# A first transfer moved to another engine's queue, and more dummy products ahead of the first real one

### Which function is being tuned?

```python
def rms_norm(x, g):
    xf = x.astype(jnp.float32)
    y = xf * lax.rsqrt(jnp.mean(xf * xf, axis=-1, keepdims=True) + NORM_EPS)
    return (y * g.astype(jnp.float32)).astype(x.dtype)
...
    for layer in range(DEPTH):
        xn = rms_norm(h, pre_norm_g[layer])
        mem_n = rms_norm(mem, mem_norm_g[layer])
        if layer < N_A_LAYERS:
            z = jnp.einsum('bsd,de->bse', xn, a_w_in[layer])
            q_pre, f_pre, i_in, g_main, mq, g_mem = split_cols(z, A_IN_SPLITS)
            o_main = hgrn2_mixer(q_pre, f_pre, i_in, lb_all[layer], a_out_norm_g[layer])
            o_main = o_main * jax.nn.silu(g_main)
            o_mem = memory_attention(mq, mem_n, w_mem_kv[layer]) * jax.nn.silu(g_mem)
            y = jnp.einsum('bse,ed->bsd', jnp.concatenate([o_main, o_mem], axis=-1), a_w_out[layer])
        ...
        h = h + rms_norm(y, post_norm_g[layer])
```

### Which lines change?

The transfer of the norm's weights leaves ScalarE's queue and becomes the second one on SyncE's, between the first x and the first weights. TensorE has nine more dummy products of the same kind: four after a wait for the landing of the norm's weights, five after a wait for the first rounded half block of x. Nothing else is touched.

```diff
--- before.py
+++ after.py
@@ -50,6 +50,8 @@
 MORE_SLOTS = 8
 WIDER = 60
 WARM = 14
+WARM_PRE = 4
+WARM_X = 5
 SEGMENTS = ((slice(0, 2), 0, HALF),)
 BANKS = 4
 HEAD_MAJOR = 5
@@ -492,9 +494,16 @@
                          lambda: (pe.wait_ge(s_r, half + 1), pe.wait_ge(s_first, 16 * 2)))
                 return work
 
+            def warm(n):
+                for _ in range(n):
+                    mm(Z[:, 0, 0:P], ones[:, :], ones[:, :], start=True, stop=True)
+
             pe.wait_ge(s_set, 1)
-            for _ in range(WARM):
-                mm(Z[:, 0, 0:P], ones[:, :], ones[:, :], start=True, stop=True)
+            warm(WARM)
+            pe.wait_ge(s_pre, 16)
+            warm(WARM_PRE)
+            pe.wait_ge(s_xhi_half, 1)
+            warm(WARM_X)
 
             for name in (("f", 0, 0), ("f", 0, 1), ("f", 1, 0), ("f", 1, 1)):
                 begin(name)
@@ -841,6 +850,7 @@
 
             src, i = UNITS[0]
             sp.dma_start(x_raw[:, 0, 0:HALF], t["x0"][0, 0, :, 0, :]).then_inc(s_x_first, 16)
+            sp.dma_start(pre_col[:, :, :], t["pre"]).then_inc(s_pre, 16)
             sp.dma_start(w_raw[0][:, 0, :], t[src][i][:, 0, :]).then_inc(s_w_first, 16)
             sp.dma_start(x_raw[:, 0, HALF:], t["x0"][1, 0, :, 0, :]).then_inc(s_x_in[0], 16)
             load_x(1)
@@ -917,7 +927,6 @@
             def x_square(p):
                 A(SQ[:, p], x_raw[:, 2 * p:2 * p + 2, :], ACT.Square).then_inc(s_xsq, 1)
 
-            act.dma_start(pre_col[:, :, :], t["pre"]).then_inc(s_pre, 16)
             nc.scalar.preload_act_table_set("natural_log_exp_and_others")
             act.wait_ge(s_pre, 16)
             act.wait_ge(s_x_first, 16)
```

### What does the profiler show before the change?

The page is one execution under the profiler, slowest core; times in us unless marked ns, Lnnn a source line. Parts: engine busy times, 40 slices in busy tenths (PEclk is TensorE's granted clock), DMA queues, the critical chain, the costliest instruction groups (busy, mean ns, idle before and its releaser), DMA issues.

```text
span 491.9 us, 6635 instructions; the slowest of 8 cores (484.2 to 491.9 us)
## 1 busy us (share of the span) xinstructions
PE 477.9 (97%) x2480; PEld 402.2 (82%) x2480; DVE 335.4 (68%) x540; ACT 300.5 (61%) x472; POOL 56.2 (11%) x39
## 2 busy tenths in 40 slices
PE   6999999999999999999999999999999899999995
PEld 5887899888898888888888888888787587678984
DVE  1595899838645665678345464688646997787895
ACT  3693778634353445654437584867528967658773
POOL 0000000063920000097600000000000000000000
PEclk8899999999999999999999999999999999999999
DMA  6971255000310005000345554636529668546481
GB/s 194 272 231 42 70 180 173 9 0 1 128 45 1 0 1 171 2 0 1 108 174 201 187 186 131 256 129 208 176 68 319 199 231 277 192 146 197 151 317 46
DMA packets 21362, 66.64 MB, mean 135 GB/s; under 512 B 4051, under 2 KB 4435, under 8 KB 20947
## 3 DMA queue, kind: packets, MB, share of 16 engines
q1 hardware_dynamic: 21187, 66.22, 41.0%
q10 hardware_dynamic: 144, 0.01, 0.0%
HBM read 65.69 MB, written 0.52 MB: 135 GB/s over the span
## 4 chain that ended last, share of the span: by engine, by line
PE 90%; DMA 5%; DVE 2%; ACT 1%; issue 1%; DVEq 0%; SPq 0%; ACTq 0%
PE Z L440 15%; PE Z L442 15%; PE Z L441 15%; PE S L418 4%; PE Z L461 3%; PE Z L463 3%; PE Z L462 3%; PE S L597 3%; DMA w_raw<-in_mem_kv 3%; PE S L617 2%; DMA w_raw<-in_a_in 2%; PE Z L564 2%; PE Z L563 2%; PE Z L562 2%; PE S L761 1%; PE S L777 1%
## 5 line engine op out<-in xcount | busy, mean ns | idle before, releaser
L1376 DVE TENSOR_TENSOR w_lo<-w_raw,w_hi 128x1024 fp32r<-128x1024 f32 x107 | 127.9, 1230 | 40.1 <-ACT w_hi L898 39.8
L898 ACT ACTIVATE w_hi<-w_raw 128x1024 fp32r<-128x1024 f32 x107 | 108.8, 1055 | 23.1 <-DMA w_raw<-in_mem_kv 9.1
L440 PE MATMUL Z<-w_hi,XS 128*128 128x512 f32 x192 | 78.4, 408 | 0.0
L442 PE MATMUL Z<-w_hi,XS 128*128 128x512 f32 x192 | 75.0, 391 | 0.0
L441 PE MATMUL Z<-w_lo,XS 128*128 128x512 f32 x192 | 74.9, 390 | 0.0
L1999 POOL TENSOR_TENSOR E<-E,T 128x512 f32<-128x512 f32 x14 | 23.9, 1705 | 183.8 <-ACT E L1017 183.3
L442 PEld LDWEIGHTS Z<-w_hi,XS 128*128 128x128 f32 x192 | 36.0, 188 | 7.7
L441 PEld LDWEIGHTS Z<-w_lo,XS 128*128 128x128 f32 x192 | 36.2, 188 | 6.5 <-issue 0.2
L440 PEld LDWEIGHTS Z<-w_hi,XS 128*128 128x128 f32 x192 | 36.2, 188 | 6.5 <-issue 0.2
L440 PE MATMUL Z<-w_hi,MHI 128*128 128x512 f32 x64 | 28.0, 437 | 2.7 <-DVE w_lo L1376 2.7
L1503 DVE TENSOR_TENSOR E<-CW 128x512 f32<-128x512 f32 x28 | 26.8, 999 | 0.0
(11 more groups left out here) (303 smaller groups left out, 1067.5 us busy)
## 6 DMA issues: line engine op xcount, KB each, us to landing
w_raw<-in_a_in SPq DMA_DIRECT2D x39, 512.0 KB, 3.6
w_raw<-in_b_in SPq DMA_DIRECT2D x24, 512.0 KB, 4.3
w_raw<-in_mem_kv SPq DMA_DIRECT2D x16, 512.0 KB, 4.2
w_raw<-in_a_out SPq DMA_DIRECT2D x12, 512.0 KB, 3.3
w_raw<-in_b_out SPq DMA_DIRECT2D x12, 512.0 KB, 5.7
x_raw<-in_x SPq DMA_DIRECT2D x7, 512.0 KB, 14.6
w_raw<-in_kv SPq DMA_DIRECT2D x4, 512.0 KB, 5.1
MT<-in_memt SPq DMA_DIRECT2D x1, 1024.0 KB, 4.6
```

The costliest lines, as they stand in the source:

```text
L440: mm(bank(j), hi(k), wh, start=(n == 0), stop=False)
L442: ins = mm(bank(j), lo(k), wh, start=False, stop=end)
L898: A(w_hi[slot(u)][:, :, :], w_raw[slot(u)][:, :, :], ACT.Copy).then_inc(s_w_hi, 1)
L1376: TT(w_lo[slot(u)][:, :, :], w_raw[slot(u)][:, :, :], w_hi[slot(u)][:, :, :].bitcast(F32), ALU.subtract)\
```

### How fast was the old version?

| what | value |
|---|---|
| time, median of 3 runs | 491.29 us (490.53 to 508.37) |
| the profiled execution's own time | 493.7 us |
| span of its slowest core (core 6) | 491.9 us |
| spans of cores 0 to 7 | 489.0, 485.4, 484.2, 487.6, 486.9, 484.5, 491.9, 485.0 us |
| mean granted clock of cores 0 to 7 | 0.991, 0.997, 1.000, 0.996, 0.996, 0.998, 0.992, 0.998 |
| core 6: TensorE busy | 477.9 us, 97% |
| core 6: VectorE, ScalarE, GpSimd busy | 335.4, 300.5, 56.2 us |
| core 6: granted clock in 8-10, 10-12, 12-14, 14-16, 16-18 us | 0.83, 0.50, 0.50, 0.50, 0.96 |

### What happened to the run time?

New time over old: 0.996, so close to no change.

| | before | after |
|---|---|---|
| time, median of 15 runs | 491.31 us | 489.00 us |
| ratio of the undisturbed runs | | 0.996, 95% interval 0.9943 to 0.9977 |
| profiled execution: its own time, span of its slowest core | 493.7, 491.9 us (core 6) | 488.77, 487.0 us (core 6) |
| spans of cores 0 to 7 | 489.0, 485.4, 484.2, 487.6, 486.9, 484.5, 491.9, 485.0 | 486.2, 486.9, 486.2, 485.2, 484.4, 484.9, 487.0, 485.1 |
| mean granted clock, lowest core | 0.991 | 0.997 |

A forecast was written before the change was run, and what follows sets the result against it. TensorE, busy almost without a gap after its first real product, was taken as the bound, so start losses count, on slowest core 6. 3.1 - 0.9 = 2.2 us less; 491.3 - 2.2 = 489.1 us, range 487.4 to 491.6.

The forecast's parts named there:

- the half-rate stretch and its cure: Core 6's start: clock at 0.50 for some 6 us after TensorE's gap, costing about 3 us; dummies fill the gap.
- 2.2 us less on the time: Core 6, the slowest: 3.1 us from full clock less 0.9 us for a later start.
- when the norm's weights land and the real work starts: Core 6's start: norm's weights land near 7.2 us, first weights rounded near 10.4, real work 0.4 to 0.9 us later.
- The price that the prediction named for the move: Start of loads: the first weights are issued one transfer, 0.42 us, later.
- what a dummy costs: TensorE's start: about 0.4 us each on core 6, 0.36 us on core 5.
- the 3 us foreseen: Core 5, early data: nine dummies end some 3 us later, under 1 us given back; 484.5 us becomes about 487.
- full payment for the half rate: Core 6's first real products: the half rate's 3.1 us counted whole as gain, before 0.9 us for later start.
- The rival named ahead: Start of every core: late norm's weights, clock falls anyway, 1.5 to 2 us delay, about 493 us; no chance given.

The follow-up runs named there:

- the other comparison: The whole change timed again, unedited, beside its two parts on one chip, against the kernel before: 489.94 us, before 491.79; ratio 0.9957.

### Why was the prediction right, and where it was not?

**The main cause.** The time is that of the latest of eight cores. Before the change the latest core lost time in its first 16 us: TensorE stood idle until the first weights had landed and were rounded, its granted clock fell to 0.50, and its first real products took up to 2.9 us longer than at full rate. In the kernel before, the slowest core had a mean granted clock at or below 0.995 in 45 of 52 executions; with the change in 1 of 24. Nine more dummies are what keeps the clock up: with them alone the slowest core was that low in 2 of 23, and the kernel took 490.5 us against 491.8 on each of two chips. The moved transfer has a share too: moved alone, with fourteen dummies, it gave 490.2 and 490.3 us. Both together took 489.0 us against 491.3 in one comparison and 489.9 against 491.8 in another. Which core is the latest also hangs on a wait between 300 and 400 us, 0.6 to 3.1 us long, whose cause was not tried.

**By what path the moved transfer gains is open.** The norm's weights did land late from ScalarE's queue, but on no profiled core did that delay the first real product by more than 0.1 us. Of 24 cores that had it there, 8 rounded the first x after 6.3 us, and on all 8 ScalarE then stood idle another 0.5 to 1.6 us for the first weights, as on core 6 of the kernel before:

```profile
9.26 0.63 ACT L926 ACTIVATE w_hi<-w_raw 128x512 fp32r<-128x512 f32 x1 [1.19 <-DMA w_raw<-in_a_in]
```

What the runs do show with the transfer moved and fourteen dummies is that the half rate costs less. On the two slowest cores of the profile before, the first and the last start of the eight products of the high parts of x's first block and its weights (line 506) lay 6.2 and 6.4 us apart; on the nine cores that fell to half rate with the transfer moved, 4.9 to 5.2; on the cores that kept full rate, 3.5 to 3.8. And the slowest core had a clock at or below 0.995 in 7 of 17 executions instead of 45 of 52. Why the stretches are shorter was not tried.

**Right: the half-rate stretch and its cure.** The prediction read a gap of 3.2 us ahead of the first real product, a granted clock of 0.50 (1.2 GHz) in the stretches after it, and said that more dummies would keep it at 1.00 (2.4 GHz). With fourteen dummies 13 of 24 cores in three profiled executions fell to half rate at their first real products, and the eight products of line 506 lay 4.9 to 6.4 us apart, first start to last start; with twenty-three, none of 40 did, and it was 3.5 to 3.6 us on all. The Trainium skill's page "TensorE: Matmul & The Clock Gate", in "Part 1: The HAM clock gate (the "warmup" mystery)", says the same of the two levels, and that the idle state is the slow one; the trace agrees, with 0.50 on core 6 behind its gap of 3.2 us and 0.96 in the stretch from 16 us. It also says there that the monitor runs free of the kernel, so that the point of change varies. By that rule a gap's length alone does not decide, and the trace agrees: with the transfer alone, core 3 fell to 0.50 after a gap of 1.94 us and core 5 kept 1.00 after one of 3.30 us.

**Right in size: 2.2 us less on the time.** 2.3 were measured, and 1.85 in the other comparison. The sum took 3.1 us for the half rate, all of it as gain, less 0.9 us for a later start. Neither held as it stood, and the two errors made up for each other, so that the closeness of the number is in part luck.

**Wrong: when the norm's weights land and the real work starts.** The prediction had the moved transfer land near 7.2 us behind x, the rounding of the first weights end near 10.4 and the real work start 0.4 to 0.9 us later on the latest core. Core 6 rounded its first x from 4.57 us, rounded its first weights until 8.32 and began real work at 8.37 us instead of 9.94, that is 1.6 us earlier. The latest of the eight cores began at 8.99 us in that execution and at 9.72 in one of the other comparison, against 9.98 before. Behind x the small transfer never came as late as it did from ScalarE's queue on some cores. Core 6 and core 1 of the kernel before, the transfer records of the first 4 us (q1 is SyncE's queue and q10 ScalarE's: packets, MB, share of the engines; then the transfer, its size, us to landing):

```profile
q1 hardware_dynamic: 118, 0.23, 19.8%
q10 hardware_dynamic: 84, 0.00, 1.4%
...
pre_col<-in_pre ACTq DMA_DIRECT2D x1, 8.0 KB, 6.6
```

```profile
q1 hardware_dynamic: 185, 0.35, 35.2%
q10 hardware_dynamic: 144, 0.01, 2.4%
...
pre_col<-in_pre ACTq DMA_DIRECT2D x1, 8.0 KB, 2.8
```

By 4 us only 84 of the 144 packets of ScalarE's queue were done on core 6, though they are 8 KB in all, and the transfer needed 6.6 us; on core 1 all 144 were done and it took 2.8. On SyncE's queue, in the profile after, it took 3.4 us on core 6 and 4.0 on core 1. The large packets of core 6 were behind too, 118 against 185. The first rounding of x, which waits for it, began after 6.3 us on 8 of 24 cores in the three profiled executions that used ScalarE's queue, and on none of 40 in the five that used SyncE's, the latest being 6.09. The Trainium skill's page "DMA: Bandwidth & Descriptors", in "Issuing engines are not separate DMA queues", states that transfers of different engines run on the same 16 DMA engines and interleave; the packets of the two queues do move in the same 4 us here. Why some cores are so far behind in these 4 us was not tried.

The price that the prediction named for the move, 0.42 us of issue, is real: over the same executions the first weights were rounded from 7.4 us on the mean of 24 cores with ScalarE's queue and from 7.8 us on the mean of 40 cores with SyncE's. But the latest core of each execution went the other way, from 9.2 to 8.6 us on average (9.3, 8.6 and 9.7 against 8.3 to 9.0, so few executions that the ranges meet). Moved alone, the transfer made the mean core 0.1 to 0.25 us longer and the slowest 1.5 us shorter.

**Wrong: what a dummy costs.** It was taken at 0.36 to 0.4 us, the mean of the fourteen of the start. That mean mixes two spacings. A dummy is two instructions; one instruction starts 0.213 us after the other at first and 0.112 us after it later. The step came between 3.9 and 7.2 us, except on two of the 64 profiled cores that had ended their fourteen dummies before it. Core 6 after the change, its dummies in two stretches of 2 us (busy us, instructions, granted clock, DMA share, GB/s):

```profile
3.00:5.00 2.00, 2.00 (x11) 1.00 0.93 95
5.00:7.00 2.00, 2.00 (x19) 1.00 0.55 114
```

So nine dummies behind the step cost about 0.22 us each. A core with early data paid less than the 3 us foreseen: core 5 began 2.2 us later, ended its first stage 1.2 us later (53.0 and 54.2), and its span grew by 0.4 us.

**Wrong: full payment for the half rate.** The prediction counted all of the half-rate time, some 3 us, as gain. The size was near: the eight products of line 506 took 2.9 us less on core 6. But with the clock at full rate the start catches up with the loads. Core 6 started 1.6 us earlier and lost no 2.9 us to half rate, 4.5 us in all, yet its first stage ended only 2.8 us earlier. With the transfer alone, a core at 1.00 throughout waited 1.5 and 0.7 us for rounded data behind its first products and was the slowest of its execution at 489.2 us. The two halves, 1.3 and 1.5 us alone, came to 1.85 us together on the chip where all three were measured, where 2.8 would be their sum; waits of this kind are a likely part of the difference, but that was not isolated. How much the whole is ahead of either part stays open; the 0.4 and 0.55 us between them are inside the intervals.

**The rival named ahead.** That the clock would fall all the same and every core start 1.5 to 2 us later did not come: no first stage at half rate in the profiled cores with twenty-three dummies.

### What carries over to other kernels?

Where the slowest of several cores sets the time, read the start of every core, not of one: what matters is the latest landing and the lowest clock, and a change that makes the mean core later can still win. Here a small first transfer did better on the queue of the large first loads, behind the one it belongs with, than on a queue of its own (1.5 us less on the time when moved alone, though the mean core lost 0.1 to 0.25 us); it is worth a trial elsewhere, not a rule. Before a late landing is blamed, look at what ended the last wait ahead of the first real work: here it was the first weights, not the transfer that was moved. Dummy products up to the first real one hold the clock, and cost next to nothing on a core whose loads come just as late; a core with early data pays for them at its start (2.2 us on core 5), though most of it came back in later waits (0.4 us of its span).

### What did the runs show of the hardware that was not expected?

- An 8 KB transfer of 144 small packets, issued at 0.74 us on a second queue beside large loads, took 2.8 us to land on one core and 6.6 us on another of the same execution of the kernel before.
- With fourteen dummies TensorE's granted clock fell after gaps of 1.8 to 3.4 us and did not fall after others of 1.7, 2.0, 3.1 and 3.3 us.
- The instructions of the dummy products, two for each, started 0.213 us apart at first and 0.112 us apart later, nearly the ratio of the two rates, although the granted clock is shown as 1.00 in both stretches. Whether the first dummies ran at half rate is not shown.
- The half rate was still there at 16 us on core 6 of the kernel before, and already 0.90 of full in the stretch from 12 to 14 us on a core with the transfer moved alone; it stretched the eight products of line 506 by 1.4 to 2.9 us over the thirteen cores that had it.
